# The output gate's projection woven between the blocks of the mLSTM keys and queries

## The edit

The gate's first 12 blocks are placed in the stream, and multiplied, each ahead of a block of mLSTM keys and queries, from the fifth (LEAD = 4) on; its last 4 follow them. The gate accumulates in bank 7 rather than bank 1, behind a wait for the last reader of bank 7 (`q_out`). The transposition of the attention weights now goes to bank 1, behind all gate blocks instead of amid them, and ScalarE copies it out behind the convolution's last taps and the Silu of the queries instead of ahead of that Silu. The Silu of the keys and the gate's sigmoid move into the first `attended_out`. The first two spare slots are freed at the end of the woven part.

```diff
@@ -62,9 +62,10 @@
 
 
 B_AQK = 0
-B_MQK = B_AQK + 2 * KT
-B_MO = B_MQK + KT
-B_AV = B_MO + KT
+B_MIX = B_AQK + 2 * KT
+LEAD = 4
+B_MO_TAIL = B_MIX + 2 * KT - LEAD
+B_AV = B_MIX + 2 * KT
 B_OUT_A = B_AV + KT
 B_MV = B_OUT_A + KT - LATE
 B_OUT_A2 = B_MV + KT
@@ -75,6 +76,16 @@
 GROUPS_W = BLOCKS // 2
 
 
+def mqk_block(k):
+
+    return B_MIX + k if k < LEAD else B_MIX + 2 * k - LEAD + 1
+
+
+def mo_block(k):
+
+    return B_MIX + LEAD + 2 * k if k < KT - LEAD else B_MIX + KT + k
+
+
 def used_after(block):
 
     return block // 2
@@ -84,7 +95,7 @@
 
 
     freed = [(-1, n) for n in range(RING)]
-    freed += [((used_after(B_MO) - 1, used_after(B_MV))[n // 2], RING + n) for n in range(SPARE)]
+    freed += [((used_after(B_MO_TAIL) - 1, used_after(B_MV))[n // 2], RING + n) for n in range(SPARE)]
     held, order = [0] * (RING + SPARE), []
     for g in range(GROUPS_W):
         first = min(freed)
@@ -122,7 +133,7 @@
         return CH * (n % SPLITS), CH, B_AQK + 2 * n, n - SPLITS + 1
     m = n - KT
     slot = m % (2 * SPLITS)
-    return NG * slot, NG, B_MQK + m, KT - SPLITS + slot // 2 + 1 if m < 2 * SPLITS else n - 2 * SPLITS + 1
+    return NG * slot, NG, mqk_block(m), KT - SPLITS + slot // 2 + 1 if m < 2 * SPLITS else n - 2 * SPLITS + 1
 
 
 
@@ -387,14 +398,14 @@
 
             def mlstm_qk(k):
 
-                w = take(B_MQK + k)
+                w = take(mqk_block(k))
                 keys(KT + k, k, bank[4:6], HEADS)
                 if k == 0:
                     pe.wait_ge(s.gates_read, 1)
                 for b in range(HEADS):
                     mm = pe.matmul(bank[6][:, TAPS * b:TAPS * (b + 1)], w[:, NG + P * b:NG + P * (b + 1)],
                                    taps[:, k, :], start=k == 0 and b == 0, stop=k == KT - 1, skip_group_check=True)
-                used(B_MQK + k, mm)
+                used(mqk_block(k), mm)
 
             def gates(k):
                 pe.matmul(bank[6][0:GW, 0:W], w_gate[:, k, :], ht_hi[:, k, :], start=k == 0, stop=False)
@@ -515,7 +526,14 @@
                         gates(kk)
                 if k == 9:
                     spread_r1()
+            def open_gate(k):
+                both_halves(mo_block(k), bank[7], taps[:, k, TAPS - T:], k == 0, k == KT - 1)
+
             for k in range(KT):
+                if k == LEAD:
+                    pe.wait_ge(s.q_out, 1)
+                if k >= LEAD:
+                    open_gate(k - LEAD)
                 mlstm_qk(k)
                 if k == 2:
                     pe.wait_ge(s.q_copied, 1)
@@ -527,16 +545,16 @@
                 if k == 8:
                     spread_keys()
 
-            for k in range(KT):
-                both_halves(B_MO + k, bank[1], taps[:, k, TAPS - T:], k == 0, k == KT - 1)
-                if k == 4:
-                    turn_weights(bank[7], probs[:, :, 0, :], s.a_ready, s.a_turned)
+            for k in range(KT - LEAD, KT):
+                open_gate(k)
+            turn_weights(bank[1], probs[:, :, 0, :], s.a_ready, s.a_turned)
             attended(1, range(KT // 2), 0, s.pta_out)
             for k in range(KT):
                 values(B_AV + k, k, bank[0], 1, 0)
                 if k == 1:
                     lstm_scores()
                 if k == 11:
+                    pe.wait_ge(s.gate_sig, 1)
                     turn_weights(bank[7], mix, s.w_ready, s.w_turned)
 
             def w_out(ks, n):
@@ -657,7 +675,7 @@
 
             def attention_step(k):
                 if k == 0:
-                    act.wait_ge(s.group_used, used_after(B_MQK))
+                    act.wait_ge(s.group_used, used_after(B_MIX))
                     act.activation(q_n.rearrange("p a d -> p (a d)"), bank[7][:], ACT.Copy).then_inc(s.q_copied, 1)
                 for b in ((0,), (1, 2), (3,))[k] if k < 3 else ():
                     act.activation(sq[:, b, :], bank[b][:], ACT.Square).then_inc(s.k_squared, 1)
@@ -730,11 +748,9 @@
             conv_last(conv_q, raw_q, 0, 0)
             act.wait_ge(s.conv_raw, 2)
             conv_last(conv_k, raw_k, CONV_W - 1, HEADS)
-            weights_out(1, bank[7], s.a_turned, s.pta_out)
             act.wait_ge(s.conv_done, 1)
             act.activation(mq, conv_q, ACT.Silu).then_inc(s.silu_done, 1)
-            act.wait_ge(s.conv_done, 2)
-            act.activation(mk, conv_k, ACT.Silu).then_inc(s.silu_done, 1)
+            weights_out(1, bank[1], s.a_turned, s.pta_out)
 
             def attended_out(kind, some, before):
                 for i in some:
@@ -745,7 +761,12 @@
                                            scale=par[:, R_N1 + k:R_N1 + k + 1])
                     a.then_inc(s.g_out, 1)
 
-            attended_out(1, range(KT // 2), 0)
+            attended_out(1, range(2), 0)
+            act.wait_ge(s.conv_done, 2)
+            act.activation(mk, conv_k, ACT.Silu).then_inc(s.silu_done, 1)
+            attended_out(1, range(2, 4), 0)
+            act.activation(sig, bank[7][:], ACT.Sigmoid, scale=r1_own).then_inc(s.gate_sig, 1)
+            attended_out(1, range(4, KT // 2), 0)
             for j in range(2):
                 act.wait_ge(s.arg_ready, j + 1)
                 act.activation(decay[:, j, :], arg[:, j, :], ACT.Exp, bias=neg_max[:, j:j + 1]).then_inc(s.exped, 1)
@@ -758,9 +779,7 @@
                                    accum_out=y_ss[:, j:j + 1])
             then(a)
             act.activation(y_rt, y_ss, ACT.Sqrt, bias=eps[:], scale=1.0 / DV).then_inc(s.ya_root, 1)
-            attended_out(0, range(G_FIRST), KT // 2)
-            act.activation(sig, bank[1][:], ACT.Sigmoid, scale=r1_own).then_inc(s.gate_sig, 1)
-            attended_out(0, range(G_FIRST, KT // 2), KT // 2)
+            attended_out(0, range(KT // 2), KT // 2)
             act.wait_ge(s.group_used, used_after(B_OUT_A2))
             for j in range(2):
                 a = act.activation(num[:, j, :], bank[4][:, DV * j:DV * (j + 1)], ACT.Square,
@@ -954,7 +973,7 @@
                     attention_step(n - KT)
 
 
-            dve.wait_ge(s.group_used, used_after(B_MO))
+            dve.wait_ge(s.group_used, used_after(B_MO_TAIL))
             dve.tensor_tensor(raw_q, bank[6][:, 0:HEADS * TAPS].rearrange("p (b s) -> p b s", b=HEADS),
                               r1_row[:, W - TAPS:].unsqueeze(1).to_broadcast([P, HEADS, TAPS]),
                               ALU.mult).then_inc(s.conv_raw, 1)
@@ -1096,13 +1115,18 @@
         return _tiles(w_in[:, c:c + n])
 
     mqk = np.concatenate([cols(C_MK, NG), cols(C_MQ, NG)], axis=2)
+    mo = cols(C_MO, CH)
+    mix = np.empty((2 * KT, P, CH), np.float32)
+    for k in range(KT):
+        mix[mqk_block(k) - B_MIX] = mqk[k]
+        mix[mo_block(k) - B_MIX] = mo[k]
     aqk = np.stack([cols(C_AK, CH), cols(C_AQ, CH)], axis=1).reshape(-1, P, CH)
     own_first = np.roll(a["w_out"], -CH * side, axis=1)
     w_out = _tiles(own_first, OUT_ROWS).reshape(KT, P, 2, CH).transpose(0, 2, 1, 3).reshape(-1, P, CH)
     ff = [_tiles(np.roll(a[n], -CH * side, axis=0), FF_ROWS).reshape(KT, P, 2, SLICES, FS) for n in ("w_gate", "w_up")]
     ff = np.stack(ff, axis=4).transpose(3, 0, 1, 2, 4, 5).reshape(-1, P, CH)
     down = _tiles(a["w_down"][:, CH * side:CH * (side + 1)], DOWN_ROWS)
-    blocks = np.concatenate([aqk, mqk, cols(C_MO, CH), cols(C_AV, CH), w_out[:KT - LATE], cols(C_MV, CH),
+    blocks = np.concatenate([aqk, mix, cols(C_AV, CH), w_out[:KT - LATE], cols(C_MV, CH),
                              w_out[KT - LATE:], ff, down])
     return np.ascontiguousarray(blocks.reshape(GROUPS_W, 2, P, CH).transpose(0, 2, 1, 3))
```

## What the kernel has to compute

```python
def mixer(h, ...):
    proj = h @ w_in
    m_qk, m_v, m_o, m_i, m_f, a_q, a_k, a_v = jnp.split(proj, split_idx, axis=-1)
    m_qk = jax.nn.silu(causal_dwconv(m_qk, conv_w, conv_b))
    m_q, m_k = jnp.split(m_qk, 2, axis=-1)
    ...
    hm = mlstm_chunkwise(m_q, m_k, m_v, i_pre, f_pre)
    hm = rms_norm(hm.transpose(0, 2, 1, 3), m_norm_w).reshape(B, S, -1) * jax.nn.sigmoid(m_o)
    ...
    ha = diff_attention(a_q, a_k, a_v, lam)
    ha = (rms_norm(ha.transpose(0, 2, 1, 3), a_norm_w) * (1.0 - lam_init)).reshape(B, S, -1)
    return jnp.concatenate([hm, ha], axis=-1) @ w_out

# x: 256 x 2048; h = rms_norm(x); x + mixer(h) and then x + swiglu(rms_norm(x)), d_ff 5632
```

## Baseline

| what | value |
|---|---|
| time before, median of 3 runs | 572.04 us (571.05 to 572.75) |
| profiled execution: slowest core (core 0), its own span | 577.6 us, granted clock 0.941 |
| the other cores' spans in it | 572.6 to 577.1 us; core 7: 572.6 us, clock 0.994 |
| page of core 0: PE, DVE, ACT busy | 469.3, 92.9, 91.5 us |
| HBM read | 185.32 MB, 321 GB/s over the span |
| core 7, last block of mLSTM keys and queries ends | 131.85 us |
| core 7, first `attended` (L439, 64 matmuls) | starts 146.47 us, 14.01 us |
| core 7, last gate blocks on the chain of waits | 9.59 us for 44 matmuls (11 blocks) |
| core 7, Silu of mLSTM queries (L735); `weights_out` (L698, two) | 0.42 us; 0.84 us |
| core 7, DMA in 160 to 175 and 190 to 205 us | 334 and 342 GB/s |
| core 7, DMA in 140 to 150 us | 306 GB/s |
| core 0, weight transfers of 90 to 300 us, issue to landing | 5.2 us at least |

### Its profile

One profiled execution on the slowest core, in us unless ns is written; L12 is line 12 of the kernel. 1 busy time (PEld: TensorE's weight loads), 2 busy tenths in 40 slices (PEclk: granted clock), 3 DMA queues, 4 the chain that ended last, 5 costly groups with the idle time before them and its releaser, 6 DMA issues.

```text
span 577.6 us, 5630 instructions; the slowest of 8 cores (572.6 to 577.6 us)
## 1 busy us (share of the span) xinstructions
PE 469.3 (81%) x2428; PEld 233.3 (40%) x2428; DVE 92.9 (16%) x205; ACT 91.5 (16%) x179; POOL 6.0 (1%) x23
## 2 busy tenths in 40 slices
PE   5889999999999999979999866666656666666665
PEld 5677778895676475333333211111111111111111
DVE  2345355577030000020000000000000000000000
ACT  2246244254333221020000000000000000000000
POOL 4000000000000000000000000000000000000000
PEclk9989999999998888867888899999999999999999
DMA  7999999998999999999999999999999999999994
GB/s 183 310 308 334 334 340 338 327 310 239 318 335 334 339 331 298 342 344 326 338 338 338 338 343 333 339 329 336 337 339 336 340 340 330 333 345 335 341 333 148
DMA packets 27048, 185.95 MB, mean 322 GB/s; under 512 B 3084, under 2 KB 3600, under 8 KB 4752
## 3 DMA queue, kind: packets, MB, share of 16 engines
q1 hardware_dynamic: 26576, 185.35, 96.8%
q10 hardware_dynamic: 448, 0.25, 0.3%
HBM read 185.32 MB, written 0.26 MB: 321 GB/s over the span
## 4 chain that ended last, share of the span: by engine, by line
DMA 52%; PE 45%; DVE 1%; SPq 1%; ACT 1%; issue 0%; DVEq 0%; ACTq 0%
DMA ring<-weights 46%; PE bank L351 18%; DMA spare<-weights 6%; PE bank L451 6%; PE bank L439 5%; PE bank L377 4%; PE bank L379 3%; PE bank L380 3%; PE bank L395 2%; PE bank L356 1%; DVE w_lo L839 0%; PE bank L400 0%; SPq L288 0%; SPq L286 0%; PE bank L401 0%
## 5 line engine op out<-in xcount | busy, mean ns | idle before, releaser
L351 PE MATMUL bank<-ring,work 128*64 128x512 f32 x688 | 175.0, 638 | 71.1 <-DMA ring<-weights 70.2
L351 PEld LDWEIGHTS bank<-ring,work 128*64 128x64 f32 x688 | 45.8, 143 | 192.6 <-DMA ring<-weights 111.6
L351 PE MATMUL bank<-spare,work 128*64 128x512 f32 x192 | 48.5, 629 | 19.6 <-DMA spare<-weights 19.6
L377 PE MATMUL bank<-ht_hi,w_hi 128*128 128x256 f32 x192 | 57.6, 300 | 5.0 <-DVE w_lo L839 4.9
L380 PE MATMUL bank<-ht_hi,w_lo 128*128 128x256 f32 x192 | 54.9, 286 | 0.0
L379 PE MATMUL bank<-ht_lo,w_hi 128*128 128x256 f32 x192 | 54.9, 286 | 0.0
L784 ACT ACTIVATE work<-bank 128x256 f32<-128x256 f32 x11 | 4.2, 383 | 245.4 <-PE bank L351 245.4
L377 PEld LDWEIGHTS bank<-ht_hi,w_hi 128*128 128x128 f32 x192 | 37.4, 195 | 11.6 <-issue 11.3
L379 PEld LDWEIGHTS bank<-ht_lo,w_hi 128*128 128x128 f32 x192 | 37.4, 195 | 0.0
L380 PEld LDWEIGHTS bank<-ht_hi,w_lo 128*128 128x128 f32 x192 | 37.3, 195 | 0.0
L839 DVE TENSOR_TENSOR w_lo<-ring,w_hi 128x1024 fp32r<-128x1024 f32 (+1 forms) x32 | 30.4, 954 | 34.5 <-ACT w_hi L648 34.3
(11 more groups left out here) (197 smaller groups left out, 248.3 us busy)
## 6 DMA issues: line engine op xcount, KB each, us to landing
ring<-weights SPq DMA_DIRECT2D x144, 1024.0 KB, 32.5
spare<-weights SPq DMA_DIRECT2D x30, 1024.0 KB, 33.6
xn<-x_win SPq DMA_DIRECT2D x4, 512.0 KB, 19.3
work<-x_own SPq DMA_DIRECT2D x1, 512.0 KB, 9.2
out_part<-work SPq DMA_DIRECT2D x2, 128.0 KB, 1.8
pad_add<-pad ACTq DMA_DIRECT2D x1, 128.0 KB, 13.4
w_if<-gate_w ACTq DMA_DIRECT2D x1, 64.0 KB, 5.7
par<-params ACTq DMA_DIRECT2D x1, 47.0 KB, 3.2
```

Of the source, the lines that this page charges most:

```text
L351: mm = pe.matmul(dst[halves[h], :], lhs, w[:, NG * h:NG * (h + 1)], start=first, stop=last)
L377: pe.matmul(dst, w_hi[:, c], ht_hi[:, k, :], start=k == 0 and b % 2 == 0, stop=False, skip_group_check=True)
```

## Timing with the edit

The edit cost 0.75% of the run time.

The changed kernel takes 576.89 us (median of 10 runs, 573.41 to 580.46), the kernel before beside it 571.88 us (10 runs, 570.61 to 574.04). The ratio is 1.0075, with a 95% interval from 1.0052 to 1.0098: about 4.3 us slower. The forecast was 568.5 us. All ratios here are of fast executions alone (any of these kernels now and then runs some per cent longer at a lower clock on one die, and the medians take those in), so a ratio can differ from the quotient of two medians by up to 0.2 of a per cent.

What follows compares the result with a forecast made beforehand. The weight stream (DMA) was taken to set the end; 5.6 us of queued work less 2.1 us of TensorE delay gave a gain of about 3.5 us, hence 568.5 us, with a range of 566.3 to 571.8.

Steps and rivals of the forecast that it cites:

- the weight stream sets the end: From about 250 us on TensorE waits for DMA, so only idle time of the DMA counts.
- its idle time among the mLSTM keys and queries vanishes: DMA idle time of 7.8 us in all, next 10 us included, was expected to vanish with the weaving.
- the gain is capped by where TensorE next frees slots: From the attention values to the first output projection, a stream further ahead stands still; 5.6 and 6.1 us are queued.
- The delay of TensorE: Ahead of the attention values: TensorE stands 2.4 us, some 0.3 come back, so 2.1 us; its work is unchanged.
- A group woven of one gate block and one block of keys and queries: Among the mLSTM keys and queries: woven with gate blocks, a group costs TensorE 3.2 us.
- The wait for the copies: Before the attended stage: ScalarE's copies end at about 6.5 us, gate blocks and turn at 4.1; TensorE stands 2.4 us.
- 0.3 us of former waits: On TensorE: some 0.3 us come back as waits for w_lo vanish.
- The 5.6 us of queued work: At the start of the attention values: a transfer lands after 10.8 us, 5.2 with idle DMA, so 5.6 us queued.
- The rival of the slow side: Later stages: cores at clock 0.81 have nothing queued, the 2.4 us wait hits the stream, 574 us; over 0.3% slower: 0.08.
- The Silu table load: In ScalarE's chain behind the convolution's last taps: 1.28 us, ahead of the Silu of 0.42 and copies of 0.84.

## Looking back

### Why the prediction was wrong

The main cause of the slowdown: TensorE reaches the attention values, where it next frees slots of the ring, 5.3 us later than before on three cores and 6.8 to 7.0 us later on five, and by then the woven stream (gate blocks placed between blocks of mLSTM keys and queries) has filled the ring. The DMA, cured of its idle time among the mLSTM keys and queries, stands still in front of the attention values instead: 182 GB/s from 160 to 175 us on core 7, where it moved 334 before. Averaged over the cores it idles 11.0 us between 110 and 190 us, 4.5 us more than before, and the kernel is 4.3 us slower. With three things changed (the attention weights transposed and copied early, the weaving in pairs of blocks, no wait left in the stage that mixes x with the attention weights, the "attended" stage) the same woven stream took 0.9943 (0.9917 to 0.9968) of the time of the kernel before.

- **That the weight stream sets the end, and that its idle time among the mLSTM keys and queries vanishes.** Right. 295, 247 and 270 GB/s became 338, 321 and 344 on core 7, and behind 190 us the DMA of every core moves 338 GB/s or more in the changed kernel.
- **That the gain is capped by where TensorE next frees slots.** Right in form. With the order of the stream left unwoven, 1.3 us more on the way to the attention values cost nothing that shows (ratio 1.0000), and 4.8 us of transposes put there cost 1.3 us of time (-0.5 to 3.0 by the interval). In the woven kernels 5.5 us less on that way brought the ratio from 1.0075 to 0.9943, 7.6 us of time (5.6 to 9.6 by the intervals).
- **The delay of TensorE, sized at 2.1 us. This is the step that failed:** the prediction took TensorE's work to be unchanged by the weaving and added a wait of 2.4 us for ScalarE's copies of the attention weights, less 0.3. The delay was 5.3 to 7.0 us, of these terms:
  - *A group woven of one gate block and one block of keys and queries was put at 3.2 us.* It takes 3.48 us. The two prices came from stretches in which each kind of block stood among its like; the cost of changing between them, 0.28 us a group, was put at nothing. It could be read in the kernel before, among the attention keys and queries: 1.01 us for 4 f32 matmuls between split-precision ones against 0.87 among their like, and 0.31 against 0.17 us for the first split matmul behind them. Over the twelve groups it makes 2.9 us rather than 12 times 0.28, as some blocks of keys and queries had other f32 work beside them before. Weaving in pairs, with half the changes, took 1.55 us off.
  - *The wait for the copies was put at 2.4 us, and 0.3 us of former waits were to fall away.* The trace shows an idle stretch of 2.25 us, and a former wait of 0.24 us is gone; these terms were right. So the stage behind the copies starts 4.9 us later than before (2.25 + 2.85 - 0.24). With the transposition and the copies early it starts 2.5 us sooner.
  - *The clock behind that wait was not thought of.* On five of eight cores TensorE ran at the lower level of 1.2 GHz for some 3 us right behind it, which made the attended stage 1.5 to 1.7 us longer.
  - *The sigmoid and the Silu of the keys inside the attended stage were not priced.* With the sigmoid's table load of 1.28 us they take ScalarE from copying the stage's results, and it takes 14.5 us instead of 14.0 on cores at full clock. With both moved further back in the stage, and the copies early, it took 14.0 again.
- **The 5.6 us of queued work, from which the delay was subtracted.** The prediction read it from the transfer issued at the start of the attention values: 10.8 us to landing, less 5.2 with an idle DMA. 5.6 - 5.3 would be no change, and 5.6 - 7.0 a loss of 1.4 us; 4.3 us were lost. The number was read on core 7 alone and at one transfer. On that core the mean rate between 110 and 190 us is 308 GB/s before and after, 8.0 us of idle time each: no gain and no loss, as the corrected sum says. But cores 2, 4 and 6 had moved 324 to 327 GB/s in that stretch before, idling for only 4 us, and core 3, like core 6, falls to 283 or 284, 13.7 us of idle time. Moreover one transfer doesn't end the hole: behind the first group of attention values TensorE computes the mLSTM scores, and the second group is freed 4.2 us after the first (transfers issued at 167.2 and 171.4 us on core 7).
- **The rival of the slow side: cores at a lower clock in the later stages have no work queued, and keep nothing.** It named 574 us, nearer to the outcome than the forecast. That TensorE's delay lands on the stream came true; that the clock is why did not. In the ten runs of the changed kernel 66 of the 80 cores had a mean clock of 0.92 to 0.95; their spans average 571.0 us, those of the 14 cores at 0.98 to 0.99 570.9 us. What the clock did cost was inside the attended stage, behind the new wait.
- **The Silu table load.** The sum charged it as 1.28 us in ScalarE's chain, and it took 1.28. The Trainium skill (ScalarE: Activation LUTs, "What ACT_TABLE_LOAD costs") gives about 1283 ns for the load and about 1380 ns more for a drain at each switch of tables. The trace agrees on the load. ScalarE's activation ahead of the load ends at 148.26 us, the load starts at 148.28, and the Silu at 149.57, 0.01 us behind the load's end. So no drain is seen on this timeline, and the measurement decides.

### What to carry to other kernels

When a stream runs ahead in a ring, an idle time of the DMA that is cured in one stage can come back at the next stage that frees no slots, as it did here, and then a delay of the consuming engine ahead of that stage's end counts in full (here 5.5 us of way were worth 7.6 us of time, 5.6 to 9.6 by the intervals). So before the work is reordered, follow the consumer up to that point on every core, including the small copies that release it, and price a block among the neighbours it will have, not among its like. The wait of 2.25 us on TensorE was followed on five of eight cores by a stretch at half clock that cost another 1.5 to 1.7 us; the price of a wait is read behind it too, not in it alone.

### What the runs showed of the hardware that was not expected

- Alternating 12 split-precision matmuls (fp32r operands, 128x256) and 8 f32 ones with 4 f32 matmuls of a gate block (128x512) costs 0.26 to 0.28 us a round over the sum of the two kinds: 3.48 us a pair against 2.33 + 0.87. Half of it is in the f32 matmuls (1.01 against 0.87 us), half in the first fp32r matmul behind them (0.31 against 0.17 us).
- The same wait of TensorE of about 2.3 us, on cores that run the same program, was followed by the lower clock on five cores and not on three: from 154 to 158 us the granted clock was 0.57 on core 3 and 1.00 on core 4, which had both stood still between 151.6 and 153.8 us. With the weaving in pairs, and the same wait of 2.25 us, it was two cores of eight. Waits of 0.93 us (no weaving) and 1.07 us (early transposition, alone and with the pairs) at this place were followed by it on none of the eight cores.
- A transfer of 1 MB that finds the queue empty, or nearly so, takes 5.0 to 6.2 us to landing (core 7 of the changed kernel), while a full queue moves 1 MB in about 3.1 us (340 GB/s). So a ring that frees one group and then pauses, as at the first group of attention values, keeps the DMA below its rate for longer than it stands idle: on core 7 nothing was queued from 164.8 to 167.2 us, 2.4 us, but 182 GB/s over 15 us are 7 us of DMA time lost.
